# x on two queues, the rows of 1/rms formed inside the first value slot, squares in column tiles, gates as one block

**Profile.** One profiled execution on the slowest core, in us unless ns is written; L12 is line 12 of the kernel. 1 busy time (PEld: TensorE's weight loads), 2 busy tenths in 40 slices (PEclk: granted clock), 3 DMA queues, 4 the chain that ended last, 5 costly groups with the idle time before them and its releaser, 6 DMA issues.

```text
span 420.9 us, 8403 instructions; the slowest of 8 cores (415.5 to 420.9 us)
## 1 busy us (share of the span) xinstructions
PE 407.9 (97%) x3527; PEld 389.0 (92%) x3527; DVE 186.3 (44%) x477; ACT 128.7 (31%) x271; POOL 37.3 (9%) x73
## 2 busy tenths in 40 slices
PE   8999898999999999999999999999999999999994
PEld 8889897899999999999989987589999999999994
DVE  3893398874111368033277729933311111111123
ACT  4884441542221376224610215421200000000023
POOL 0082000200001023000000004200400000000000
PEclk9999999999999999999999999999999999999999
DMA  7999442006113713343645486999999999998001
GB/s 179 271 312 289 124 120 55 0 0 201 51 50 87 171 51 102 114 132 111 170 144 159 124 269 145 285 308 338 330 335 302 333 342 332 319 303 306 6 2 52
DMA packets 30092, 77.12 MB, mean 183 GB/s; under 512 B 4300, under 2 KB 12201, under 8 KB 29542
## 3 DMA queue, kind: packets, MB, share of 16 engines
q1 hardware_dynamic: 28820, 75.61, 58.4%
q10 hardware_dynamic: 594, 0.80, 0.7%
q0 software_dynamic: 640, 0.16, 0.5%
HBM read 73.60 MB, written 5.06 MB: 187 GB/s over the span
## 4 chain that ended last, share of the span: by engine, by line
PE 77%; SPq 10%; DVE 7%; DMA 2%; ACT 1%; issue 1%; DVEq 0%; ACTq 0%
PE PS L1923 14%; PE PS L1954 12%; PE PS L407 9%; PE PS L409 8%; PE PS L408 8%; PE PS L484 8%; SPq L396 5%; PE PS L1869 4%; DMA bias_by_distance<-bias_by_dist 2%; PE PS L1968 2%; DVE conv_k L783 2%; SPq L1612 1%; PE PS L1743 1%; SPq L587 1%; PE PS L1712 1%
## 5 line engine op out<-in xcount | busy, mean ns | idle before, releaser
L407 PE MATMUL PS<-wv_high,x_low 128*128 128x384 f32 (+1 forms) x168 | 55.2, 328 | 3.1 <-ACT values_attn L508 2.0
L408 PE MATMUL PS<-wv_low,x_high 128*128 128x384 f32 (+1 forms) x168 | 53.6, 319 | 0.0
L409 PE MATMUL PS<-wv_high,x_high 128*128 128x384 f32 (+1 forms) x168 | 53.6, 319 | 0.0
L1923 PE MATMUL PS<-x_scaled,weights 128*128 128x132 f32 x416 | 50.7, 276 | 0.0
L1923 PEld LDWEIGHTS PS<-x_scaled,weights 128*128 128x128 f32 x416 | 48.6, 190 | 0.0
L1938 DVE TENSOR_TENSOR hidden<-hidden_relu 128x132 f32<-128x132 f32 x32 | 9.4, 295 | 84.2 <-ACT hidden_relu L1931 84.2
L409 PE MATMUL PS<-x_high,ring_high 128*128 128x342 f32 (+1 forms) x144 | 46.0, 320 | 0.0
L408 PE MATMUL PS<-x_low,ring_high 128*128 128x342 f32 (+1 forms) x144 | 45.9, 319 | 0.0
L1954 PE MATMUL PS<-hidden,weights 128*128 128x132 f32 x352 | 43.2, 276 | 0.0
L1954 PEld LDWEIGHTS PS<-hidden,weights 128*128 128x128 f32 x352 | 41.3, 190 | 0.0
L484 PE MATMUL PS<-x_own,ring 128*128 128x132 f32 (+1 forms) x320 | 39.2, 277 | 0.0
(11 more groups left out here) (415 smaller groups left out, 660.5 us busy)
## 6 DMA issues: line engine op xcount, KB each, us to landing
weights<-in_w SPq DMA_DIRECT2D x56, 512.0 KB, 13.9
ring<-in_w SPq DMA_DIRECT2D x30, 512.0 KB, 4.8
late_slot<-in_w SPq DMA_DIRECT2D x8, 512.0 KB, 13.3
x_raw<-in_x SPq DMA_DIRECT2D x7, 514.0 KB, 11.8
wv_raw<-in_wv SPq DMA_DIRECT2D x2, 1536.0 KB, 25.2
bias_of_pairs<-bias_by_distance SPq DMA_DIRECT2D x16, 128.0 KB
ak_slot<-in_w SPq DMA_DIRECT2D x4, 512.0 KB, 6.4
bias_pair<-bias_of_pairs SPq DMA_DIRECT2D x4, 512.0 KB, 9.5
```

Source lines behind the costliest of these rows:

```text
L407: pe.matmul(out, ll, rh, start=(n == 0), stop=False)
L408: pe.matmul(out, lh, rl_, start=False, stop=False)
L409: mm = pe.matmul(out, lh, rh, start=False, stop=(n == len(terms) - 1))
L1923: mm = pe.matmul(PS[:, 2 + f % 2, 0:OWN], w[:, k], xg2[:, k, :], start=(k == 0), stop=(k == KD - 1))
```

**Timings so far.**

| what | before |
|---|---|
| time, median of 3 runs (lowest to highest) | 424.3 us (423.36 to 427.23) |
| the profiled execution's own time | 422.75 us |
| its span, slowest core | 420.9 us |
| spans of the 8 cores | 415.5 to 420.9 us |
| granted TensorE clock, by core | 0.989 to 0.998 |
| PE busy | 407.9 us, 97% |
| DVE, ACT, POOL busy | 44%, 31%, 9% |
| SyncE in the issue of one later load, behind a full queue | 18.50 us from 15.12 us on |
| store of the rows of 1/rms issued | at 39.14 us |
| their broadcast issued | at 44.37 us |

**Task.**

```python
z = rmsnorm(x, g_mix) @ w_in            # rmsnorm: x * rsqrt(mean(x * x) + 1e-6) * g
(aq, ak, av, mq, mk, mv, mo, mi, mf, hq, hf, hi, hg) = split(z)
qk, conv_new = causal_conv(concatenate([mq, mk]), conv_buf, conv_w); qk = silu(qk)
ig = mi + gate_b[0]
lf = log_sigmoid(mf + gate_b[1])        # gates of the mLSTM
# sample attention: s = q . k + rel_bias[bucket], softmax over the cached keys, then . v
x = x + mix @ w_out
x = x + square(relu(rmsnorm(x, g_ffn) @ w_up)) @ w_down
```

**Patch.** x of depths 3, 5 and 7 is loaded from ScalarE's queue, the others from SyncE's as before. SyncE issues the third value weights and the loads behind them only when the rows of 1/rms have been spread. The sums of squares become matmuls with 32 columns of ones as the stationary operand, four of them side by side in one bank, and two steps inside the first value slot (behind depths 3 and 6) transpose them to columns and turn the columns of 1/rms into rows. GpSimd copies the gate weights into a block of 36 columns (input gates at 0, forget gates at 32), and one product replaces two. The transposes of the gates wait for the input of the second convolution instead of its end. At the end of the layer's first half, the bias rows of the sample scores are multiplied as a rounded high and a low part, the sample weights are transposed whole, and the transposes of the heads are regrouped.

```diff
-        def product(pe, out, terms):
-
-            for n, (lh, ll, rh, rl_) in enumerate(terms):
+        def product(pe, out, terms, first=0, behind=None):
+
+            for n, (lh, ll, rh, rl_) in list(enumerate(terms))[first:behind]:
                 pe.matmul(out, ll, rh, start=(n == 0), stop=False)
                 pe.matmul(out, lh, rl_, start=False, stop=False)
                 mm = pe.matmul(out, lh, rh, start=False, stop=(n == len(terms) - 1))
...
-                mm = product(pe, PS[:, b, 0:w], [(XH[:, k, ts], XL[:, k, ts], WVH[g][:, k, :], WVL[g][:, k, :]) for k in range(KD)])
+                terms = [(XH[:, k, ts], XL[:, k, ts], WVH[g][:, k, :], WVL[g][:, k, :]) for k in range(KD)]
+                if s == 0:
+                    for n, inner in ((3, squares_T_pe), (6, rstd_rows_pe), (KD, None)):
+                        mm = product(pe, PS[:, b, 0:w], terms, {3: 0, 6: 3, KD: 6}[n], n)
+                        if inner:
+                            inner(pe)
+                else:
+                    mm = product(pe, PS[:, b, 0:w], terms)
             elif kind == "gates":
-                for n in range(2):
-                    ns = slice(256 + HM * n, 256 + HM * (n + 1))
-                    mm = product(pe, PS[0:HM, b, OWN * n:OWN * (n + 1)],
-                                 [(WVH[0][:, k, ns], WVL[0][:, k, ns], XH[:, k, 0:OWN], XL[:, k, 0:OWN]) for k in range(KD)])
+                pe.wait_ge(on("gate_weights"), 3)
+                mm = product(pe, PS[0:32 + HM, b, 0:OWN], [(WGH[:, k], WGL[:, k], XH[:, k, 0:OWN], XL[:, k, 0:OWN]) for k in range(KD)])
...
+        BY_SCALAR_QUEUE = (3, 5, 7)
...
                 if k:
-                    sp.dma_start(x_raw[:, k, :], i_["x"][k]).then_inc(loaded("x", k)[0], 16)
+                    if k not in BY_SCALAR_QUEUE:
+                        sp.dma_start(x_raw[:, k, :], i_["x"][k]).then_inc(loaded("x", k)[0], 16)
                     continue
...
+        def later_loads_sync(sp):
+            sp.wait_ge(on("rstd_ready"), 32)
             sp.dma_start(wv_raw[2], i_["wv2"]).then_inc(loaded("wv", 2)[0], 16)
             sp.dma_start(xg, i_["x"][:, :, 0:NXG].rearrange("k p t -> p k t")).then_inc(loaded("xg", 0)[0], 16)
...
+            for k in BY_SCALAR_QUEUE:
+                act.dma_start(x_raw[:, k, :], i_["x"][k]).then_inc(loaded("x", k)[0], 16)
             mk_high_act(act, 0)
...
             act.wait_ge(on("squares_psum"), 1)
-            act.activation(rcol[:, 0:NCOL], PS[:, 7, RCOL_AT:RCOL_AT + NCOL], ACT.Sqrt, bias=eps)
-            act.activation(rcol[0:NT, NCOL:], PS[0:NT, 7, RCOL_AT + NCOL:RCOL_AT + NCOL + 1], ACT.Sqrt, bias=eps[0:NT]).then_inc(on("rms"), 1)
+            act.activation(sqsum[0:32, 2 * P:2 * P + NT], PS[0:32, 5, ROW_AT:ROW_AT + NT], ACT.Copy)
+            act.activation(sqsum[:, 0:2 * P].rearrange("p (b t) -> p b t", b=2), PS[:, 6:8, ROW_AT:ROW_AT + P], ACT.Copy)\
+               .then_inc(on("rms"), 1)
+            act.wait_ge(on("squares_psum"), 2)
+            act.activation(rcol[:, 0:NCOL].rearrange("p (b g) -> p b g", b=2),
+                           PS[:, 6:8, ROW_AT:ROW_AT + P].rearrange("p b (g n) -> p b g n", n=32)[:, :, :, 0], ACT.Sqrt, bias=eps)
+            act.activation(rcol[0:NT, NCOL:], PS[0:NT, 5, ROW_AT:ROW_AT + 1], ACT.Sqrt, bias=eps[0:NT]).then_inc(on("rms"), 1)
...
             pe.wait_ge(on("squares_added"), KD - 1)
-            for c in range(NCOL + 1):
-                r = P if c < NCOL else NT
-                mm = pe.matmul(PS[0:r, 7, RCOL_AT + c:RCOL_AT + c + 1], tokens_of_column(sqacc, c), ones[:, 0:1], start=True, stop=True)
-            mm.then_inc(on("squares_psum"), 1)
+            for b in range(2):
+                for g in range(4):
+                    pe.matmul(PS[32 * g:32 * g + 32, 6 + b, ROW_AT:ROW_AT + P], ones[:, 0:32], tokens_of_column(sqacc, 4 * b + g),
+                              start=True, stop=True)
+            pe.matmul(PS[0:32, 5, ROW_AT:ROW_AT + NT], ones[:, 0:32], tokens_of_column(sqacc, NCOL), start=True, stop=True)\
+              .then_inc(on("squares_psum"), 1)
...
+        def squares_T_pe(pe):
+            pe.wait_ge(on("ident_in"), 16)
+            pe.wait_ge(on("rms"), 1)
+            for b in range(2):
+                pe.transpose(PS[:, 6 + b, ROW_AT:ROW_AT + P], sqsum[:, b * P:(b + 1) * P], ident)
+            pe.transpose(PS[0:NT, 5, ROW_AT:ROW_AT + 32], sqsum[0:32, 2 * P:2 * P + NT], ident[0:32, 0:32]).then_inc(on("squares_psum"), 1)
 
         def rstd_rows_pe(pe):
-            pe.wait_ge(on("ident_in"), 16)
             pe.wait_ge(on("rcol_ready"), 1)
...
+        def gate_weights_pool(pool):
+            pool.wait_ge(on("mk_psum"), 6)
+            for w in (WGH, WGL):
+                ins = pool.memset(w.bitcast(F32), 0.0)
+            ins.then_inc(on("gate_weights"), 1)
+            pool.wait_ge(on("gate_weights"), 1)
+            pool.wait_ge(on("wv_low"), 1)
+            for w, src in ((WGH, WVH[0]), (WGL, WVL[0])):
+                for n in range(2):
+                    ins = pool.tensor_copy(w[:, :, 32 * n:32 * n + HM], src.bitcast(F32)[:, :, 256 + HM * n:256 + HM * (n + 1)])
+                ins.then_inc(on("gate_weights"), 1)
 
         def rstd_rows_act(act):
-            act.wait_ge(on("rstd_by_tile"), 1)
+            act.wait_ge(on("rcol_ready"), 2)
...
-                link(dve, "dve_order", ins)
+                ins.then_inc(on("conv_done"), 1)
+                dve.wait_ge(on("conv_done"), 2 * n + 1)
...
-            pe.wait_ge(on("conv_done"), 2)
+            pe.wait_ge(on("conv_done"), 3)
...
-                own, sample = ((hm_own, vs[:, 512:768]) if c < 2 else (hh_own, vs[:, 770:1026]))
-                cs = slice(c % 2 * P, c % 2 * P + P)
-                pe.transpose(PS[:, 6 + c // 3, c % 3 * OWN:c % 3 * OWN + P], own[:, cs], ident)
-                t = pe.transpose(PS[:, 6 + c // 3, c % 3 * OWN + P:c % 3 * OWN + OWN], sample[:, cs], ident[0:NT, 0:NT])
+                pe.transpose(PS[:, 6 + c // 3, c % 3 * OWN:c % 3 * OWN + P], (hm_own, hh_own)[c // 2][:, c % 2 * P:c % 2 * P + P], ident)
+            for c in range(4):
+                at = 512 + 258 * (c // 2) + c % 2 * P
+                t = pe.transpose(PS[:, 6 + c // 3, c % 3 * OWN + P:c % 3 * OWN + OWN], vs[:, at:at + P], ident[0:NT, 0:NT])
...
+        @part("key_rows", "pool")
+        def _(pool):
+            pool.wait_ge(on("key_bias_in"), 16 * 3)
+            pool.wait_ge(on("scores_used"), 4)
+            link(pool, "pool_order", pool.tensor_copy(rexp_high, rexp))
+            pool.tensor_tensor(rexp_low, rexp, rexp_high.bitcast(F32), ALU.subtract)
+            pool.tensor_copy(keyrows_r, keyrows).then_inc(on("sample_operands"), 1)
...
-                pe.matmul(PS[:, n, 0:HALF_KEYS], rexp, keyrows[:, n * HALF_KEYS:(n + 1) * HALF_KEYS],
-                          start=True, stop=False, skip_group_check=True)
+                for w in (rexp_high, rexp_low):
+                    pe.matmul(PS[:, n, 0:HALF_KEYS], w, keyrows_r[:, n * HALF_KEYS:(n + 1) * HALF_KEYS],
+                              start=(w is rexp_high), stop=False, skip_group_check=True)
...
+            pe.wait_ge(on("biased"), 6)
             for k in range(8):
                 r = P if k < 7 else NT
-                t = pe.matmul(PS[0:r, 1, 32 * k:32 * k + 32].rearrange("p (a r) -> p a r", a=4), ps_[:, k * P:k * P + r],
-                              ident.rearrange("p (a r) -> p a r", r=32)[:, :, 0:2 * NT], start=True, stop=True)
+                t = pe.transpose(PS[0:r, 2 + k // 4, k % 4 * P:(k % 4 + 1) * P], ps_[:, k * P:k * P + r], ident)
...
+            pe.wait_ge(on("sample_copied"), 1)
...
-            ("v", 0, 0): [("rstd_rows",), ("wv_split", 1), ("rstd_broadcast",), ("conv_keys", 0), ("conv_keys", 1)],
-            ("v", 3, 0): [("wv_split", 2)],
+            ("v", 0, 0): [("rstd_broadcast",), ("later_loads",), ("bias_spread",), ("conv_keys", 0)],
+            ("v", 1, 0): [("wv_high", 1), ("wv_low", 1), ("conv_keys", 1)],
+            ("v", 4, 0): [("wv_high", 2)],
             ("v", 5, 0): [("silu_keys", 0)],
             ("gates", 0, 0): [("silu_keys", 1)],
-            ("v", 0, 1): [("gates",)],
+            ("v", 0, 1): [("gates",), ("wv_low", 2)],
...
-        TIMELINE = [("start",), ("bias_store",), ("squares",), ("bias_spread",)]
+        TIMELINE = [("start",), ("bias_store",), ("squares",), ("gate_weights",), ("rstd_rows",)]
```

More of the change, by code:

```diff
@@ L201, in program @@
         qblk = view(place("sample_q_blocks", R_SAMPLE + 2956, 128), 0, a=4, r=32)
+        keyrows_r = place("key_rows_rounded", R_SAMPLE + 1800, NKEY, F32R)
+        rexp_high, rexp_low = (place(f"bias_rows_{n}", R_SAMPLE + at, P, F32R) for n, at in (("high", 3504), ("low", 3632)))
         ov = place("sample_values_rows", R_SAMPLE + 900, P)
@@ L228, in program @@
         va = view(R_va, 0, i=NPT, n=520)
+        WGH, WGL = (view(place(f"gate_weights_{n}", A2 + 1028 + 520 * t + 8, KD * 36, F32R), 0, k=KD, n=32 + HM) for n, t in (("high", 5), ("low", 6)))
```

(48 more changed lines are left out.)

**Outcome.** The edit cost 0.51% of the run time.

The changed kernel is slower: 426.05 us, median of 20 runs, against 424.76 us for the kernel before in 20 runs beside them; the ratio is 1.0051, 95% interval 1.0034 to 1.0067.

The account below looks back on a forecast made before the run. The prediction took TensorE, busy 97% of the span, as the bound. Its terms, 1.4 + 0.6 + 3.5 + 1.0 + 0.2 + 0.5 = 7.2 us saved, gave 417.3 us, range 413.5 to 421.5.

Parts of the forecast that it names:

- x on two queues: At the start: may end TensorE's 1.5 us wait for x_low but takes bandwidth from x of depths 1 and 2; -0.5 us, uncertain.
- counter case: No gain: x of depths 1 and 2 land 3 us later, ScalarE stalls the value slots by another 4 us; 424 us.
- Waits behind ScalarE and the convolution: TensorE's waits of 2.0, 1.1 and 1.2 us around the value products: convolution some 6 us earlier, about 3.5 of 4.3 us gone.
- Holding back the loads costs nothing on the path: Sending the later loads behind the broadcast of the 1/rms rows is free, as the third value group is read much later.
- Gates as one block: Gate products: one block halves 48 matmuls that take 2.9 us; -1.4 us.
- Squares: Sums of squares (1.8 us and a small remainder) become overlapping column tiles, with three transposes added in the slot; -0.6 us net.
- Key rows: The key rows' product (2.0 us) goes to rounded operands, half of it taken off; -1.0 us.
- Regrouped head transposes and whole sample transposes: The regrouped head transposes and the full sample transposes nearly cancel; -0.2 us.
- shift as a whole: The later stages, bound by TensorE, should move as a whole by the 7.2 us summed; no term of its own.

**Why the prediction was wrong.**

**Main cause.** The kernel became slower because three tiles of x (1.5 MB), issued from ScalarE's queue at 0.91 us, came ahead of the first key weights and of x of depths 0 to 2. With x put back on SyncE's queue and the rest of the change kept, the ratio to the kernel before was 0.993 (0.9892 to 0.9967) instead of 1.0051; with only the x loads moved in the kernel before it was 1.0205 (1.0105 to 1.0306). With the same three tiles put first on SyncE's own queue, and nothing on ScalarE's, the first key product came at 13.75 us (7.0 us with x in order): the order is enough.

**The step that failed: x on two queues, -0.5 us.** The prediction took x on two queues for a small gain. It was the smallest term of the sum but for one, called uncertain, and it measured about +5 us (1.0051 against 0.993). The prediction saw that bandwidth would be taken from x of depths 1 and 2, and put 3 us on it as its counter case. They were used 8.9 and 10.9 us later on the slowest core (19.11 against 10.21, 23.57 against 12.71), and the key weights and x of depth 0, which it didn't count, were late too, as ScalarE issued at 0.91 us, ahead of SyncE's first key weights at 1.19 us. SyncE's own issues slipped as well: on that core x of depth 2 was issued at 9.35 us, at 5.31 us before. The profile before already had what is needed. Its windows (us, PE, PEld, DVE, ACT and POOL busy with counts, PE clock, DMA share, GB/s):

```profile
5.00:10.00 5.00, 5.00 (x34) 5.00 (x33) 2.97 (x5) 2.02 (x4) 0.00 (x0) 1.00 0.93 234
10.00:15.00 5.00, 4.87 (x24) 3.10 (x23) 4.47 (x7) 4.79 (x7) 0.00 (x0) 1.00 1.02 288
15.00:20.00 5.00, 4.56 (x29) 4.59 (x30) 4.45 (x6) 2.91 (x5) 0.00 (x0) 1.00 0.96 266
```

The DMA engines are busy 0.93 to 1.02 of the time from 5 us on. So there was little idle time for a second queue to fill. What it changed was the order, and the old order was that of use: in the first 20 us the DMA engines moved 236 GB/s on the median core of the changed kernel and 223 GB/s before (only the slowest core fell, from 224 to 183), and still the first key product came 5.1 us later. The Trainium skill, page "DMA: Bandwidth & Descriptors", section "Issuing engines are not separate DMA queues", says that transfers from any issuing engine run on the same 16 engines and interleave, and that issuing from several saves only issue time. This case's traces agree that the queues share the engines: the first 128 KB, issued at 1.2 us in both kernels, were used at 9.37 us with the second queue and at 4.30 us without. Of issue time hardly any was saved: SyncE was through with its loads of x at 10.1 to 14.0 us by core, with three tiles fewer, and at 9.9 to 14.9 us before.

**Waits behind ScalarE and the convolution, -3.5 of 4.3 us: mechanism right, size too large.** The prediction said the convolution would start 6 us earlier; counted from the copied rows, it starts 7.1 us earlier, and with all x on SyncE's queue it started at 45.0 us instead of 52.0. In that kernel, issuing the later loads early again took the gain away (ratio 1.0008 instead of 0.993), as the broadcast of the rows then was issued 4.6 to 5.2 us behind their store and not 1.3 to 1.4 us. But the 4.3 us stood on core 0. Added up per core, these waits were 4.3, 4.1, 2.3, 1.9, 2.3, 3.9, 1.6 and 1.5 us before, median 2.3 us; after, 1.8, 0, 0.2, 1.4, 0.7, 0, 0.9 and 0 us, median 0.45 us. The median core wins 1.85 us, and 1.9 us with all x on SyncE's queue.

**"Holding back the loads costs nothing on the path": wrong in part.** The third value group is multiplied late, but ScalarE splits its weights early and in order. Its timeline on the slowest core of the changed kernel:

```profile
62.72 2.78 ACT L683 ACTIVATE wv_high<-wv_raw 128x3072 fp32r<-128x3072 f32 x1 [1.99 <-DMA wv_raw<-in_wv]
65.40 0.61 ACT L515 ACTIVATE values_mlstm_hgrn<-PS,rstd_columns 128x128 f32<-128x128 f32 x2
```

ScalarE stands 1.99 us for weights that now come late, then splits them for 2.78 us, while a finished slot waits. From there it goes on without a pause, with two slots, a table load of 1.28 us and a sigmoid of 1.07 us between them. TensorE waits for these two slots for 0.45 us before the gates and 1.38 us behind them: together 1.8 us.

**The small terms.** Gates as one block: forecast -1.4 us, measured 3.05 to 1.65 us for the whole slot. (The row of 2.9 us that the prediction used is of 16 of the 48 matmuls, but all 48 overlap within 3.05 us, so its price was right.) Squares: forecast -0.6 us net; the old matmuls held TensorE from 33.60 to 35.49 us, the new ones take 0.66 us and the transposes in the slot 0.43 us, so -0.8 us. Key rows: forecast -1.0 us, measured 1.9 to 1.2 us, with 0.3 us of a new wait for GpSimd. Regrouped head transposes and whole sample transposes: forecast -0.2 us, measured 1.65 to 1.0 us and 1.84 to 0.93 us, so -1.6 us.

The sum had no term for waits that the change brings. TensorE, with less to do ahead of the attention's transposes of the weights, now stands there for 0.8 to 1.3 us on every core, where the kernel before shows no wait. On the slowest core:

```profile
PE PS L1762 <- DVE weights_pair L1750: 0.7, 1, 0.7
PE PS L1762 <- DVE weights_T L1777: 0.3, 1, 0.3
```

One of VectorE's scalings there (L1750) takes 1.85 to 2.10 us, against a median of 0.49; it took 1.85 to 1.97 us on six cores before, too, but TensorE didn't wait for it then.

**The later stages "shift as a whole".** They did from the MLP on: what a core had gained or lost where its MLP starts, it had within 0.3 us at its end. But the metric is the slowest of 8 cores, and the start became less even: the last key product lay between 31.9 and 36.0 us by core before and between 36.7 and 42.8 us after. Without the x part the forecast sum would still have been too large: about 6.7 us against 424.5 x (1 - 0.993) = 3.0 us. The rows nearly account for this. On the median core with all x on SyncE's queue, gates, squares, key rows, transposes and shorter waits add up to 1.4 + 0.8 + 0.7 + 1.6 + 1.9 = 6.4 us, and new waits take back 0.3 us (key rows), 1.0 us (attention) and 0.65 us (for the low part of the first value weights): an estimate of 4.4 us. The median core's span (median over the executions) was 415.05 us there and 419.05 us in the kernel before, 4.0 us less. No run took these terms apart.

**What to carry to other kernels.**

Before loads are spread over a second queue, look at how busy the DMA engines are in that stretch. Here they stood at 0.93 to 1.02, and the second queue changed the order of arrival far more than the rate: what was issued early from an idle engine held up what was needed first. Loads that aren't needed yet do harm in another place too: holding them back behind a small store and broadcast on the path was worth 0.8% here. A gain read from the slowest core's waits is that core's; look at the median core before it is summed. And where TensorE gets somewhere earlier, look for the engine that it will then wait for.

**What the runs showed of the hardware.**

TensorE's granted clock fell from 1.00 (2.4 GHz) to 0.50 (1.2 GHz) at the start of the changed kernel, where TensorE stood idle for 3.95 us among its warm-up matmuls. Windows of its slowest core (columns as above):

```profile
0.00:5.00 5.00, 3.91 (x18) 3.91 (x19) 0.35 (x4) 1.49 (x2) 0.20 (x4) 1.00 0.56 72
5.00:10.00 5.00, 1.42 (x8) 1.23 (x7) 0.11 (x1) 0.42 (x1) 0.00 (x0) 0.95 0.91 206
10.00:15.00 5.00, 3.81 (x14) 3.43 (x14) 0.89 (x2) 0.58 (x1) 0.00 (x0) 0.50 1.00 230
15.00:20.00 5.00, 3.97 (x15) 3.37 (x14) 2.98 (x5) 2.45 (x5) 0.00 (x0) 0.52 0.90 221
20.00:25.00 5.00, 4.62 (x23) 3.06 (x22) 3.13 (x5) 3.24 (x5) 0.00 (x0) 1.00 1.00 358
```

On this core it didn't set the end: the chain runs through the transfer of x until 23.57 us and through ScalarE and VectorE behind it, with no TensorE in it. On five of the other cores (1, 3, 4, 6 and 7) it is part of the loss: there the chain runs through the first key products, which take 0.29 us each at the halved clock and 0.16 us later, at the full one. From the chain of core 4:

```profile
12.46 1.22 PE PS L701 x4
13.69 0.29 PE PS L709
...
27.40 0.16 PE PS L709
```

The products at the lower clock last from 13.69 to 18.57 us there, so it costs some 2 us on that core (an estimate from these rows). The idle time in which the clock fell comes from the late key weights and x; no run kept the clock up with x late.

In the attention output of core 4 of the changed kernel (423.3 us, the second slowest) TensorE stopped in the middle of a run of matmuls that have no wait between them:

```profile
284.82 0.70 PE L1793 MATMUL PS<-weights_T,values_attn 128*64 128x128 f32 x14
287.57 0.97 PE L1793 MATMUL PS<-weights_T,values_attn 128*64 128x32 f32 x14 [2.05 <-issue]
```

Other cores of the changed kernel stopped there for 0 to 0.8 us and at L1465 for up to 1.3 us, and the kernel before has stops of 0.3 to 0.5 us at other lines. The cause is open; no run took it apart.
